# Early expert-weight loads, a shorter router tail and a split first gather in a one-core transformer step with 32 experts

**Profile.** How to read it: one execution, slowest core, us unless ns; L and a number is a source line. 1 busy time by engine, 2 the same in 40 slices (tenths; PEclk the granted TensorE clock), 3 DMA queues, 4 the chain that set the end, 5 groups by cost and what they waited for, 6 DMA issues and landing times.

```text
span 1192.4 us, 14623 instructions
## 1 busy us (share of the span) xinstructions
PE 1142.4 (96%) x5711; PEld 545.2 (46%) x5711; DVE 404.8 (34%) x710; ACT 306.6 (26%) x497; POOL 39.5 (3%) x92
## 2 busy tenths in 40 slices
PE   7999999989999999999999999999999998999995
PEld 5889699863333333333333333333333333333332
DVE  5445684623222313231333222222222222223134
ACT  6752543432111111112121111111111111111125
POOL 2005300000000000000000000000000000000000
PEclk9999999999999999999999999999999999999999
DMA  9930435498999999999999999999999999999994
GB/s 360 341 155 1 196 142 209 189 394 350 418 428 427 429 430 428 428 429 428 428 428 430 427 429 429 428 429 427 430 428 428 428 428 429 427 430 427 428 424 167
DMA packets 35793, 444.51 MB, mean 373 GB/s; under 512 B 4180, under 2 KB 4756, under 8 KB 8112
## 3 DMA queue, kind: packets, MB, share of 16 engines
q1 hardware_dynamic: 26704, 327.43, 65.7%
q10 hardware_dynamic: 7920, 113.27, 22.3%
q0 software_dynamic: 1136, 3.36, 0.7%
HBM read 440.31 MB, written 3.73 MB: 372 GB/s over the span
## 4 chain that ended last, share of the span: by engine, by line
PE 94%; ACT 2%; another core or an unknown queue 1%; DVE 1%; DMA 1%; issue 0%; SPq 0%; ACTq 0%; DVEq 0%
PE ps L459 38%; PE ps L473 18%; PE ps L333 15%; PE ps L436 7%; PE ps L466 3%; PE ps L480 2%; PE ps L481 2%; PE ps L442 2%; PE ps L451 1%; ACT roundedA L324 1%; DMA regionB<-in_w_mk 1%; PE ps L1868 1%; PE ps L1880 1%; PE ps L448 1%; PE ps L1654 0%
## 5 line engine op out<-in xcount | busy, mean ns | idle before, releaser
L459 PE MATMUL ps<-regionB,regionP 128*64 128x512 f32 x1024 | 235.1, 602 | 9.3 <-DMA regionB<-in_w_up 9.3
L459 PE MATMUL ps<-regionA,regionP 128*64 128x512 f32 x1024 | 228.0, 602 | 9.4 <-DMA regionA<-in_w_up 8.6
L473 PE MATMUL ps<-regionD,regionP 128*64 128x512 f32 x992 | 224.8, 595 | 0.0
L794 DVE TENSOR_TENSOR regionP<-ps,regionP 128x512 f32<-128x512 f32 x32 | 22.1, 691 | 391.1 <-PE ps L442 391.1
L459 PEld LDWEIGHTS ps<-regionA,regionP 128*64 128x64 f32 x1024 | 72.4, 138 | 153.7 <-issue 138.7
L459 PEld LDWEIGHTS ps<-regionB,regionP 128*64 128x64 f32 x1024 | 68.4, 137 | 139.7 <-issue 127.7
L473 PEld LDWEIGHTS ps<-regionD,regionP 128*64 128x64 f32 x992 | 68.5, 137 | 129.1 <-issue 129.1
L788 DVE SCALAR_TENSOR_TENSOR roundedP<-regionP,roundedP 64x512 fp32r<-64x512 f32 x62 | 43.8, 746 | 161.1 <-ACT roundedP L639 161.1
L436 PE MATMUL ps<-regionP 128*64 128x512 f32 x384 | 90.5, 607 | 1.2 <-DVE regionP L754 1.2
L660 ACT ACTIVATE regionP<-ps 128x512 f32<-128x512 f32 x31 | 18.5, 597 | 284.3 <-PE ps L436 284.3
L824 DVE TENSOR_TENSOR regionP<-ps,regionP 128x1024 f32<-128x1024 f32 (+1 forms) x48 | 58.5, 1218 | 89.2 <-PE ps L481 85.5
(11 more groups left out here) (304 smaller groups left out, 1127.7 us busy)
## 6 DMA issues: line engine op xcount, KB each, us to landing
regionA<-in_w_up SPq DMA_DIRECT2D x64, 2048.0 KB, 40.2
regionB<-in_w_up SPq DMA_DIRECT2D x64, 2048.0 KB, 42.7
regionD<-in_w_down ACTq DMA_DIRECT2D x54, 2048.0 KB, 14.7
regionD<-in_w_down SPq DMA_DIRECT2D x8, 2048.0 KB, 18.8
regionD<-in_w_mv SPq DMA_DIRECT2D x4, 1024.0 KB, 20.7
regionD<-in_w_out SPq DMA_DIRECT2D x4, 1024.0 KB, 11.3
regionD<-in_w_mq SPq DMA_DIRECT2D x4, 1024.0 KB, 4.9
regionD<-in_w_mo SPq DMA_DIRECT2D x4, 1024.0 KB, 4.8
```

The lines of the kernel that those rows point to most:

```text
L459: ins = pe.matmul(ps[64 * half:64 * half + 64, n_, :], XTe[:, k % 4, k // 4, :], w[:, k, 1024 * half + 512 * n_:1024 * half + 512 * n_ + 512],
L473: ins = pe.matmul(ps[64 * n_:64 * n_ + 64, at_bank, :], rows[:, k, :], w[:, k, 512 * n_:512 * n_ + 512], start=(k == 0), stop=(k == KT - 1))
```

**Timings so far.**

| what | value |
|---|---|
| median of 3 runs | 1193.44 us (1192.91 to 1193.49) |
| profiled execution, its own time | 1194.19 us |
| span in the profile | 1192.4 us |
| TensorE busy | 1142.4 us (96%) |
| DMA, mean over the span | 444.51 MB, 373 GB/s |
| gather products (L436), 384 in 32 gathers | 90.5 us |

**Task.**

```python
    t = h.reshape(-1, D)
    logits = (t @ w_router + b_router).astype(jnp.float32)
    top_v, top_i = lax.top_k(logits, TOP_K)
    gates = jax.nn.softmax(top_v, axis=-1)
...
        xb = t[tk]
        uu = xb @ w_up[eid] + b_up[eid]
        glu = jnp.minimum(uu[:, :D_FF], SWIGLU_LIMIT)
        lin = jnp.clip(uu[:, D_FF:], -SWIGLU_LIMIT, SWIGLU_LIMIT)
        act = glu * jax.nn.sigmoid(SWIGLU_ALPHA * glu) * (lin + 1.0)
        yb = act @ w_down[eid] + b_down[eid]
        return yb * wt[:, None].astype(yb.dtype)
```

**Patch.** The small tensors of the stages ahead of the experts lie elsewhere, so that pieces of the first two experts' weights and the `w_mo` quarters have room earlier, and SyncE's queue issues them at other points. The router's sum over seven channel groups is taken inside the eighth projection, and the eighth group goes straight into the logits' bank. The four chosen are marked by `match_replace` and one comparison instead of index search and three operations. The first gather is split by token tiles and into two banks, so that the first half can be turned while the second runs. Expert 1 is gathered between expert 0's up products, and the turn of expert 0 comes behind expert 1's first up product. Before the last pair ends, its slots are turned one expert earlier. All else is unchanged.

```diff
-    t += [("mo7", "D"), ("rpart", "A"), ("x2_5", "A"), ("x2_6", "A"), ("router", "D"), ("x2_7", "A")]
+    t += [("rpart", "A"), ("mo7", "D"), ("router", "D"), ("x2_5", "A"), ("x2_6", "A"), ("x2_7", "A")]
     t += [("rank", "D")]
...
-        KTs = reg(RB0 + 2048, 2048).rearrange("p (k m) -> p k m", k=KT)
+        KTs = reg(RB1 + 6144, 2048).rearrange("p (k m) -> p k m", k=KT)
...
-        rpart = reg(RA + 6656, NT)
+        rpart = reg(RA + 10752, NT)
...
-        probs_p = reg(RB0, 2048).rearrange("p (l h m) -> p l h m", l=2, h=4)
+        probs_p = reg(CAT_at, 2048).rearrange("p (l h m) -> p l h m", l=2, h=4)
...
-        wsqH = [parts(RA + w, 2048) for w in (0, 2048, 12288, 14336)]
-        wsqL = [parts(RD + 2048 * c_, 2048) for c_ in range(4)]
+        sq_at = [RD + 2048 * c_ for c_ in range(4)] * 2 + [RA, RD, RA + 12288, RD + 4096]
+        sq_high = [RA + w for w in (0, 2048, 12288, 14336)] * 2 + [w + 2048 for w in sq_at[8:]]
+        wsq = [reg(w, 2048).rearrange("p (k f) -> p k f", k=KT) for w in sq_at]
+        wsqL, wsqH = [parts(w, 2048) for w in sq_at], [parts(w, 2048) for w in sq_high]
...
+        sq_behind = [None] * 4 + [f"out{2 * i + 1}" for i in range(4)] + ["mq3", "mq3", "mq7", "mq7"]
...
+        def gather_part(pe, i, f):
+            n = TILES[i][1]
+            for hd in range(2):
+                ins = pe.matmul(ps[64 * hd:64 * hd + 64, 7 - f, 256 * f:256 * f + 256], OH[0:n, i, 0:SLOTS],
+                                Hm[0:n, i, 512 * hd + 256 * f:512 * hd + 256 * f + 256], start=(i == 0), stop=(i == 2))
+            return ins
...
-            has(pe, "x2_7"), has(pe, "rank")
+            has(pe, "x2_7")
             pe.wait_ge(S("first_slots"), 1)
-            pe.wait_ge(S("Hm"), 3)
-            pe.wait_ge(S("moe_zero"), 2)
-            gather(pe, 7, 0).then_inc(S("gathered"), 1)
+            for i in range(3):
+                pe.wait_ge(S("Hm"), i + 1)
+                ins = gather_part(pe, i, 0)
+                if i == 2:
+                    ins.then_inc(S("first_half"), 1)
+                ins = gather_part(pe, i, 1)
+            ins.then_inc(S("gathered"), 1)
+            pe.wait_ge(S("first_half"), 2)
+            gather_turn(pe, 7, (0, 1)).then_inc(S("first_half"), 1)
             pe.wait_ge(S("gather_read"), 1)
-            gather_turn(pe, 7).then_inc(S("gather_turned"), 1)
+            gather_turn(pe, 6, (2, 3)).then_inc(S("gather_turned"), 1)
+            has(pe, "rank")
...
+            def expert_0():
+                pe.wait_ge(S("first_half"), 4)
+                up(0, 0, 0, 0)
+                pe.wait_ge(S("tokens_in"), 1)
+                up(0, 0, 0, 1)
+                pe.wait_ge(S("slots"), 1)
+                gather(pe, 7, 1).then_inc(S("gathered"), 1)
+                up(0, 0, 0, 2)
+                pe.wait_ge(S("gather_read"), 2)
+                gather_turn(pe, 7).then_inc(S("gather_turned"), 1)
+                up(0, 0, 0, 3)
+            def expert_1():
+                pe.wait_ge(S("tokens_in"), 2)
+                pe.wait_ge(S("up_read"), 1)
+                up(1, 1, 0, 0)
+                turn(0)
+                gates_turn()
+                pe.wait_ge(S("Gm"), 3)
+                slots_turn(pe, 7, 0, 2).then_inc(S("slots_turned"), 1)
+                for c_ in range(1, 4):
+                    up(1, 1, 0, c_)
+                    if c_ == 1:
+                        pe.wait_ge(S("bias_low"), 2)
+                    else:
+                        pe.wait_ge(S("combined"), c_ - 1)
+                    down_bias(pe, c_ - 1).then_inc(S("combine"), 1)
+                pe.wait_ge(S("slots"), 2)
+                pe.wait_ge(S("slots_read"), 1)
+                gather(pe, 7, 0).then_inc(S("gathered"), 1)
+                pe.wait_ge(S("act"), 1)
+                down(0, 0)
+                pe.wait_ge(S("gather_read"), 3)
+                gather_turn(pe, 7).then_inc(S("gather_turned"), 1)
+                turn(1)
+                down(0, 1)
...
+                if ahead_of_last:
+                    pe.wait_ge(S("tokens_in"), E)
+                    slots_turn(pe, 7, E - 2, 2).then_inc(S("slots_turned"), 1)
...
+            act.wait_ge(S("first_half"), 1)
+            act.activation(XG[:, 0:256], ps[:, 7, 0:256], ACT.Copy).then_inc(S("first_half"), 1)
             act.wait_ge(S("gathered"), 1)
-            act.activation(XG[:, :], ps[:, 7, :], ACT.Copy).then_inc(S("gather_read"), 1)
+            act.activation(XG[:, 256:512], ps[:, 6, 256:512], ACT.Copy).then_inc(S("gather_read"), 1)
...
+            def tokens(q0=0, q1=4, at_bank=7):
+                g = g_moe.rearrange("p (h q) -> p q h", h=2)[:, q0:q1].unsqueeze(3).broadcast_to([P, q1 - q0, 2, SLOTS])
+                return dve.tensor_tensor(XTe[:, q0:q1], ps[:, at_bank, 128 * q0:128 * q1].rearrange("p (q h s) -> p q h s", h=2, s=SLOTS), g,
...
+            rank = bank("rank", 96).rearrange("p (i e) -> p i e", i=3)
+            slots([(0, 0), (1, 0)], ("first_slots", "slots"), rank)
+            dve.tensor_copy(rankx, rank).then_inc(freed["D"], 1)
+            has(dve, "rank")
+            dve.tensor_scalar(nt1[:, :], top8[:, :, 0], -1.0, None, ALU.mult).then_inc(S("top"), 1)
             dve.tensor_reduce(nover, rankx.rearrange("p i e -> p (i e)"), AX.X, ALU.max).then_inc(S("rank_max"), 1)
+            dve.wait_ge(S("first_half"), 3)
+            tokens(0, 2).then_inc(S("first_half"), 1)
             dve.wait_ge(S("gather_turned"), 1)
-            tokens().then_inc(S("tokens_in"), 1)
+            tokens(2, 4, 6).then_inc(S("tokens_in"), 1)
             dve.wait_ge(S("gate_e"), 3)
...
+            def load_square(g):
+                w = a[("w_out", "w_mq", "w_mo")[g // 4]]
+                load(wsq[g], w[g % 4], square_in(g)[0])
...
-            has(sp, "oT3")
-            sp.wait_ge(S("hist_out"), 32)
-            for i in range(4):
-                has(sp, f"out{2 * i + 1}")
-                load(wsq[:, i], a["w_mq"][i], f"wsq_in{i}")
-            for i in range(4):
-                has(sp, f"mq{2 * i + 1}")
-                load(wsq[:, i], a["w_mo"][i], f"wsq_in{i}")
-            load_up0(2)
-            has(sp, "PV3")
-            sp.wait_ge(S("v_out"), 16)
-            sp.wait_ge(S("states_out"), 32)
-            for i in range(4):
+            def load_up1(i):
                 load(upB[:, 2 * i:2 * i + 2, :], up_src(1)[:, 2 * i:2 * i + 2, :], f"upB_in{i}")
             def load_down0(i):
                 load(wdn[:, 4 * i:4 * i + 4, :], down_src(0)[:, 4 * i:4 * i + 4, :], f"down_in{i}")
-            has(sp, "mo3")
+            def behind(name):
+                sp.wait_ge(filled, J.filled_at(name))
+            for g in range(4):
+                load_square(g)
+            behind("o1")
+            sp.wait_ge(S("states_out"), 32)
+            load_up1(0)
+            for g in range(4, 8):
+                has(sp, f"out{2 * (g - 4) + 1}")
+                load_square(g)
+            load_up0(1)
+            behind("mq1")
+            load_square(8)
+            load_square(9)
+            behind("mq5")
+            load_square(10)
+            load_square(11)
+            behind("s3")
+            load_up1(3)
+            behind("PT4")
+            load_up1(1)
+            behind("PV3")
+            sp.wait_ge(S("v_out"), 16)
+            load_up1(2)
+            behind("mo1")
             load_up0(0)
+            behind("mo3")
             load_down0(0)
-            has(sp, "mo7")
+            behind("mo5")
             load_up0(3)
-            sp.wait_ge(filled, J.filled_at("router"))
-            load_up0(1)
+            behind("mo7")
             load_down0(1)
+            behind("router")
+            sp.wait_ge(S("hist_out"), 32)
+            load_up0(2)
             moe_sync(sp)
...
                 if k > 3:
                     act.wait_ge(S("sqsum2"), k - 3)
                 act.activation(sq2[:, k % 3, :] if k else sq2_sum, xT[:, k, :], ACT.Square).then_inc(S("sq2"), 1)
...
+            took(act, "router")
+            act.wait_ge(S("const2"), 6)
+            ms2 = bank("router", 3 * (E + 1)).rearrange("p (i c) -> p i c", i=3)[:, :, E]
+            act.activation(rs2[:, 0:2], ms2[:, 0:2], ACT.Sqrt, bias=col_eps, scale=1.0 / (32 * D)).then_inc(S("root"), 1)
+            act.activation(rs2[0:LS, 2:3], ms2[0:LS, 2:3], ACT.Sqrt, bias=col_eps[0:LS, :],
+                           scale=1.0 / (32 * D)).then_inc(S("root"), 1)
...
+            dve.scalar_tensor_tensor(below16, ident, float(CHOSEN - 1), below, ALU.mult, ALU.add).then_inc(S("gwr"), 1)
             dve.tensor_copy(ones16, ones).then_inc(S("gwr"), 1)
...
             for i, (t0, n) in enumerate(TILES):
-                dve.max_index(topi[0:n, i, :], top8[0:n, i, :], logit[0:n, i, :]).then_inc(S("top_at"), 1)
+                dve.match_replace(marked[0:n, i, :], top8[0:n, i, :], logit[0:n, i, :], 2 * LOWEST / 3).then_inc(S("top_at"), 1)
             dve.wait_ge(S("top_at"), 3)
```

(179 more changed lines are left out.)

101 lines of the change are left out of this document (43 added, 58 removed).

**Outcome.** Change in run time: +1.5%.

The changed kernel takes 1211.54 us (1211.17 to 1212.12), the kernel before 1193.18 us beside it: a ratio of 1.0154, 95% interval 1.0137 to 1.0172. It is slower by 18.4 us. The profiled execution took 1212.12 us, its span is 1210.3 us.

The account below looks back on a forecast made before the run. The prediction took expert-weight loading to bound the kernel from about 300 us to near the end. 5.7 us from the front plus 1.5 us from the gap in the loads made 7.2 us: 1186.2 us, range 1183.0 to 1189.8.

Parts of the forecast that it names:

- bound by the loading of expert weights: From about 300 us to near the end: DMA engines fully busy at 428 GB/s while TensorE has idle time.
- The sum for the front: Ahead of the experts: earlier place product and gather, split gather and higher clock bring the first up product 5.7 us forward.
- The place product: Behind the last projection: simpler comparison, direct bank reads and later token turns let it start 2.8 us earlier.
- the gather: First expert's gather, behind the place product: it starts about 3 us earlier.
- the steps between the gather's end and the first product: Splitting the gather and starting on half the tokens saves about 1 us of the 2.1 us there.
- the 1.7 us for a gather at a higher clock: First gather, slow at mean granted clock 0.66: shorter idle time ahead may regain up to 2.7 us; 1.7 counted.
- The gap in the loads: At 290 to 300 us, 2.2 us lost as expert 1's pieces were freed late; 1.5 us of it comes back.
- the 7.2 us of the forecast: Whole kernel: total gain, 5.7 us from the front and 1.5 us from the loads at 290 to 300 us.
- The one way to end slower that was named: In-order queue: two expert pieces ahead of projection weights take 9.8 us, ending at 1196 us; chance of slower 0.04.

**Why the prediction was wrong.**

The main cause of the 18.4 us: in 31 of the 32 experts the change puts the turn of the up rows (TensorE's transposition of what the up products gave) ahead of the second down product of the expert before, where it waits 1.2 us for ScalarE. With that order alone put back, the changed kernel takes 1189.62 us instead of 1211.54; with that order alone brought into the kernel before, that kernel takes 1206.30 us instead of the 1193.61 measured beside it.

- **The step that failed: that the kernel is "bound by the loading of expert weights" from about 300 us on, carried over from the kernel before to the changed one.** The prediction costed the front (the stage ahead of the experts) and the first two experts, and put the change in TensorE's work in the loop over the other experts at nothing, without a reason. In the diff the order of two calls in that loop was exchanged, by a context line (`turn(e)`) that stays while the lines around it move. The turn needs ScalarE's copy of the up rows (1.03 us), which can't start before the gather turn, the transposition of the next expert's tokens, has read the buffer that both share. With the second down product (3.58 us) between them, TensorE hardly ever saw it; without, TensorE waits 1.2 us in each of 31 experts, 36.8 us in all. The turn behind the wait also takes 1.09 us instead of 1.02. By this order alone a pair of experts, one round of the loop, goes from 55.14 to 57.68 us.
- **A second cost in the loop, also overlooked.** The gathers' third token tile went from 128 rows to the 64 that hold tokens. That saves no time and costs 0.30 us a gather: the pair goes on to 58.28 us. With 128 rows again the changed kernel takes 1202.48 us, 9.1 us less. It counts only because the wait above has made TensorE the bound: with the turn also put back, 128 or 64 rows give 1189.74 and 1189.62 us.
- **"From 300 us on the kernel is bound by the loading" was right for the end of the kernel before, and did not protect it.** With 1 MB of 12 left out in 27 experts the kernel before falls to 1168.89 us, and TensorE is busy 100% late in the loop. But that leaves it only 24.7 us of slack over the whole loop, and the two costs are 15.5 pairs times 3.14 us, 48.7 us. Less the slack and the 4.2 us that the first product came earlier, 19.8 us are left, near the 18.4 measured. The changed kernel stays at 1212.09 us with those bytes left out: its bound is TensorE. By rate alone the loads are still slower: at 428 GB/s the 12.58 MB of an expert take 29.4 us, a pair 58.8, against 58.28 of TensorE. But TensorE begins with the weights of two experts loaded, and a lead that shrinks by 0.5 us a pair can last the 16 pairs. In the kernel before, at 3.7 us a pair, it lasted some seven: TensorE is busy 100% from 300 to 600 us and first waits for weights at 691 us, so the idle time that the prediction reads at 900 to 1000 us was not there from 300 us on. A bound must be told from the whole loop, with what is in store at its start, and not from the two rates.
- **What the slack is made of.** In the profiled execution of the kernel before, TensorE waits 17.9 us for weights, in eleven waits. Behind three of them, each over 2 us, the granted clock fell, as in this stretch, and the sixteen products there took some 5.35 us instead of 3.65, about 5 us in all. Together that is near the 24.7 us: a wait can cost more than its own length, and the slack is larger than the waits listed:

```profile
1010.00:1020.00 10.00, 7.78 (x30) 2.18 (x28) 0.00 (x0) 0.00 (x0) 0.00 (x0) 0.83 1.01 429
```

- **The sum for the front: 5.7 us forecast, 4.2 measured.** The place product came 2.5 us earlier (2.8 forecast), the gather 2.95 (3), and the steps between the gather's end and the first product took 1.2 us less (1). The term that failed is the 1.7 us for a gather at a higher clock: it took 5.33 us for 5.40 before, at a mean granted clock of 0.71 in the stretch 260 to 270 us (0.66 before), thus still part of it at 1.2 GHz instead of 2.4, although TensorE had stood idle for less time ahead of it. One execution of each is not enough to tell, since the gather's time differs between executions; the other traces agree. With the front as before, the gather took 4.3 us in the two other kernels traced; with the changed front, 4.3 to 4.6 us in four others. Their first products came at 270.24 us with the front as before and at 266.17 to 266.51 with the changed one, 3.7 to 4.1 us earlier.
- **The gap in the loads: 1.5 us forecast, about right, by a difference.** The stretch at 290 to 300 us has no gap left. With the turn put back, the bytes moved by 400 us (a stretch from the start, the last two numbers are DMA share and GB/s) are, before and with it put back:

```profile
0.00:400.00 400.00, 381.83 (x2120) 263.80 (x2120) 181.70 (x320) 154.28 (x237) 37.44 (x90) 0.99 0.70 283
```

```profile
0.00:400.00 400.00, 386.84 (x2156) 267.26 (x2158) 182.26 (x320) 156.34 (x241) 36.61 (x93) 1.00 0.72 289
```

6 GB/s over 400 us are 2.4 MB, 5.6 us at 428 GB/s: the front's 4.2 and some 1.4 from the gap, to about 1 us, as the rates are rounded. The kernel with the turn put back gains 4.0 us (interval 2.5 to 4.8), below the 7.2 us of the forecast: the mechanism of the front was right, with the clock's term missing. Where the last 1.6 us between the loads' lead and the time went was not traced.
- **The one way to end slower that was named, projections waiting for their weights behind expert pieces in the same queue, did not happen:** the last projection ended at 254.65 us, 0.1 us later than before.

**What to carry to other kernels.**

In a loop where loading and TensorE take nearly the same time, find for each engine how much slack it has over the whole loop, buffers filled ahead included, before calling anything off the path: here TensorE had 24.7 us, under 0.8 us an expert. Read a diff's loop body for the order of what remains, context lines included: the work between a producer's last input and its consumer is what hides the producer, and moving 3.6 us of products out of that place alone made the kernel before 12.7 us slower, three times what the front gained.

**What the runs showed of the hardware.**

Contracting over 64 rows instead of 128 took no less time, and changing to it and back cost some 0.15 us on each side: in the chain of waits the gather went from 2.58 to 2.72 us and the down product behind it from 3.43 to 3.58. The same 0.15 us show in the kernel before, where the first down product, behind a gather of the same form (128 rows by 64 columns), took 3.43 us, and the second, behind the gather turn (128 by 128), 3.58. The Trainium skill, page "TensorEngine Tiling (Array Packing)", section "Key Properties", says that a change of the tiling mode, not of the tile alone, drains TensorE. The 0.30 us a gather agree with it, and go away when all gathers have 128 rows; that the drain itself is the cause, no run here shows.

A full DMA share was not always the full rate: the changed kernel's loads moved 408 GB/s at 290 to 300 us at a DMA share of 1.00, and 428 at 900 to 1000 us at 1.01. Why was not looked into.
